# The setup of a decoder trunk on one core: token tiles and the first two projections by halves of the tokens

## The chip, the cores and the metric

The kernel runs on one core of one Trainium2 chip. The metric is the device time of one execution in microseconds (us), taken as the median of several runs.

## The reference, cut to what matters

The model has 1024 tokens of width 1024 and two layers. Only its beginning matters here: the first RMSNorm and the first columns of the first projection, and the tables for the rotary positions.

```
def rmsnorm(x, g):
    y = x * lax.rsqrt(jnp.mean(x * x, axis=-1, keepdims=True) + NORM_EPS)
    return y * g
...
h = x
for l in range(DEPTH):
    u = rmsnorm(h, ln1_g[l])
    proj = u @ w_in[l]
    ...
    h = h + mixed @ w_out[l]
    u = rmsnorm(h, ln2_g[l])
    h = h + (silu(u @ w_ffn_gate[l]) * (u @ w_ffn_up[l])) @ w_ffn_down[l]
return rmsnorm(h, final_norm_g)
```

What is left out are the four mixers on the columns of `proj`, one of them with a rotary key at the angles positions * inv_freq.

## The kernel before, in words

The kernel holds the activations transposed: `h` is 128 partitions by 8 blocks of channels (`KT` = 8) by 1024 tokens. It is a list of stages with one part for each engine. A stage ends when SP, ScalarE, VectorE and TensorE have each added 1 to the semaphore `left`; GpSimd then clears the semaphores and opens the next stage (`open_next`, L179). SP, ScalarE and VectorE wait at that door. TensorE adds its 1 early and runs one more product of this stage (`third_ahead`) before it passes.

Products are made of single-pass matrix multiplies on split operands: the weights as `w_hi` and `w_lo`, the activations as `u_hi` and `u_lo`, three multiplies (hi*hi, hi*lo, lo*hi) for each block of channels k and each half of 512 tokens (`HALF`). A slot of weights is 128 columns of the projection; GpSimd splits it by two operations of 128x1024 (`split_slot`, L223 and L226).

The setup stage, the only one that the change touches, does this:

- SP (`setup_sp_part`) loads the constants, then the token tiles `x_in` 0 and 1 (128 tokens each, 512 KB), two weight slots, the token tiles 2 to 7 (L348), then a third weight slot; when all of `h` is written it stores `h` to memory (L356).
- TensorE (`setup_pe_part`) first makes the outer product of ones and positions (L509), then transposes each token tile by 8 transposes (L518) into one of two pairs of banks of its accumulator memory (PSUM); tile t waits until the copy of tile t-2 is out. Then it runs the products of slots 0 and 1 over all 1024 tokens (L240), k by k. At k = 4 of the second product it waits for `rs_diagonal` and multiplies it by ones (L529): that spreads the inverse norms of the tokens over the partitions. After the second product it adds to `left` and runs the third product.
- ScalarE (`setup_act_part`) copies each transposed tile from PSUM into `h` (L478), then makes `u_hi` = `h` times gain in 8 pieces of 128x1024 (L483), then the sums of squares of the tokens (L488) and their inverse roots (L493). After L529 it copies the spread norms to `rs` (L495) and makes the cosine and sine tables (L500, L502).
- VectorE (`setup_dve_part`) works in the order of its code: small steps on the lower bounds (L388 to L412), 23 small steps on `lam_work` (L432 to L443, each waiting for the one before), the 8 pieces of `u_lo` of 128x1024 (L296), the angle steps (L449 to L455), `rs_diagonal` (L458), and at the end one step on the rotary table (L462).
- GpSimd (`setup_pool_part`) splits slots 0 and 1 as they land, and slot 4 (the third) once the first product is done (`next_done`).

The next stage (`group_bd`) begins with three products in a row for TensorE; the first of them needs a split weight slot whose last step is VectorE's `w_lo` at L875, the sixth operation of VectorE in that stage.

Of the kernel before, what the change touches and what calls it, by code (L numbers as in the profile page):

```python
# [35 lines left out]
P = 128  # L36
# [44 lines left out]
def build(nc, x, positions, vec_table, w_in, w_uq, w_ukv, w_a, w_x, lb_logits, lam, w_out,  # L81
# [6 lines left out]
    with ctx:  # L88
# [42 lines left out]
        def at_r(name, kb, shape, dtype=F32):  # L131

            return nc.alloc_sbuf_tensor_at(name, shape, dtype, offset=R0 + kb * KB)
# [10 lines left out]
        def pair(p, rows=slice(0, P)):  # L144
            return ps[rows, 2 * p:2 * p + 2, :]

        def wide(ap):

            return ap.rearrange("p (b n) -> p b n", b=2)
# [142 lines left out]
        def norm_dve(dve, F, m, hi, lo, gain):  # L292

            _, _, hi_done, lo_done = F
            dve.wait_ge(hi_done, m + 1)
            nc.vector.scalar_tensor_tensor(lo, h[:, m, :], gain, hi.bitcast(F32), ALU.mult, ALU.subtract)\  # L296
                .then_inc(lo_done, 1)
# [16 lines left out]
        def ln1(m):  # L314
            return vecs[:, V_LN1 + m:V_LN1 + m + 1]
# [21 lines left out]
        PF = at_r("pos_float", 80, [1, S])  # L337
        AN = at_r("angle", 84, [64, S])
        RK = at_r("turns", 88, [64, S])
        def setup_sp_part(sp):  # L340
            sp.dma_start(CO[:, :], consts[:, :]).then_inc(small_loaded, 16)
            sp.dma_start(LMI[:, :], level_masks[:, :]).then_inc(small_loaded, 16)
            sp.dma_start(LW[:, 0, :], lb_logits[:, :]).then_inc(small_loaded, 16)
            sp.dma_start(LV[:, 0, :], lam[:, :]).then_inc(small_loaded, 16)
            sp.dma_start(PI_[:, :], positions[:, :]).then_inc(small_loaded, 16)
            sp.dma_start(vecs[:, :], vec_table[0:P, :]).then_inc(small_loaded, 16)
            for t in range(TT):
                sp.dma_start(XIN[t][:, :], x[t * P:(t + 1) * P, :]).then_inc(x_loaded[t], 16)  # L348
                if t == 1:
                    load_bd_slots(sp, 0)  # L350

            sp.wait_ge(slot_split, 1)
            load_third_slot(sp, 0)
            sp.wait_ge(h_written, TT)
            for k in range(KT):
                sp.dma_start(h_rows[k], h[:, k, :]).then_inc(h_moved, 16)  # L356
            sp.wait_ge(h_moved, 16 * KT)
# [10 lines left out]
        def setup_dve_part(dve):  # L368
# [47 lines left out]
            def turn(ins):  # L416
                nonlocal r
                r += 1
                ins.then_inc(rope_step, 1)
                dve.wait_ge(rope_step, r)  # L420

            c = 0

            def lam_next(ins):
# [17 lines left out]
            lam_next(nc.vector.scalar_tensor_tensor(v(4), v(4), 2.0, v(5), ALU.mult, ALU.add))  # L442
            lam_next(nc.vector.tensor_scalar(lbt[:, 3, :], v(4), -LRU_C, None, ALU.mult))  # L443

            for m in range(KT):
                norm_dve(dve, norm0, m, uhi[:, m, :], ulo[:, m, :], ln1(m))

            dve.wait_ge(pos_done, 1)
            turn(nc.vector.tensor_scalar(wide(AN[:, :]), pair(2, slice(0, 64)), CO[0:64, K_FREQ:K_FREQ + 1],  # L449
                                         None, ALU.mult))  # L450
            turn(nc.vector.tensor_scalar(RK[:, :], AN[:, :], 1.0 / (2 * math.pi), ROUND, ALU.mult, ALU.add))
            turn(nc.vector.tensor_scalar(RK[:, :], RK[:, :], ROUND, None, ALU.subtract))
            for part in (TWO_PI_1, TWO_PI_2, TWO_PI_3):
                turn(nc.vector.scalar_tensor_tensor(AN[:, :], RK[:, :], -part, AN[:, :], ALU.mult, ALU.add))
            turn(nc.vector.tensor_scalar(AN[:, :], AN[:, :], PI_BELOW, -PI_BELOW, ALU.min, ALU.max))  # L455

            dve.wait_ge(x_rs, 2)
            nc.vector.tensor_tensor(  # L458
                RD[:, :, :], XMS[:, :].rearrange("p (t o) -> p t o", o=1).broadcast_to([P, TT, P]),
# [5 lines left out]
        def setup_act_part(act):  # L465
            act.wait_ge(small_loaded, 96)
            nc.scalar.activation(LV[:, 1, :], LV[:, 0, :], ACT.Abs).then_inc(lam_soft, 1)
            act.wait_ge(lam_soft, 1)
            nc.scalar.activation(LV[:, 1, :], LV[:, 1, :], ACT.Exp, scale=-1.0).then_inc(lam_soft, 1)
            act.wait_ge(lb_step, 3)  # L470
            nc.scalar.activation(LW[:, 3, :], LW[:, 2, :], ACT.Exp).then_inc(ready0, 1)
            act.wait_ge(ready0, 5)
            act.wait_ge(lb_step, 15)
            nc.scalar.activation(LW[:, 7:10, :], LW[:, 7:10, :], ACT.Ln).then_inc(ready0, 1)
            for t in range(TT):

                act.wait_ge(proj_done, t + 1)
                nc.scalar.activation(  # L478
                    h[:, :, t * P:(t + 1) * P],
                    pair(t % 2).rearrange("p b (k t) -> p (b k) t", t=P), ACT.Copy).then_inc(h_written, 1)  # L480
            act.wait_ge(h_written, TT)
            for m in range(KT):
                nc.scalar.activation(uhi[:, m, :], h[:, m, :], ACT.Copy, scale=ln1(m)).then_inc(norm0[2], 1)  # L483
            for t in range(TT):
                act.wait_ge(x_loaded[t], 16)
                if t >= 2:
                    act.wait_ge(x_sq, t - 1)
                nc.scalar.activation(XSQ[t % 2][:, :], XIN[t][:, :], ACT.Square,  # L488
                                     accum_out=XMS[:, t:t + 1]).then_inc(x_sq, 1)
            act.wait_ge(x_sq, TT)  # L490
            nc.scalar.activation(XMS[:, :], XMS[:, :], ACT.Ln, scale=1.0 / D, bias=eps[:, 0:1]).then_inc(x_rs, 1)
            act.wait_ge(x_rs, 1)
            nc.scalar.activation(XMS[:, :], XMS[:, :], ACT.Exp, scale=-0.5).then_inc(x_rs, 1)  # L493
            act.wait_ge(ms_done, 1)
            nc.scalar.activation(wide(RS[:, :]), pair(3), ACT.Copy).then_inc(rs_part, 1)  # L495
            act.wait_ge(rope_step, 7)
            nc.scalar.activation(RK[0:32, :], AN[0:32, :], ACT.Abs).then_inc(act_step, 1)
            act.wait_ge(act_step, 1)

            nc.scalar.activation(RT[0:32, :], RK[0:32, :], ACT.Sin, scale=-1.0,  # L500
                                 bias=half_pi[0:32, 0:1]).then_inc(ready0, 1)
            nc.scalar.activation(RT[32:64, :], AN[32:64, :], ACT.Sin).then_inc(ready0, 1)  # L502

        def setup_pe_part(pe):
            pe.wait_ge(small_loaded, 96)
            pe.wait_ge(ready0, 3)
            pe.wait_ge(pos_ready, 1)
            for half in range(2):
                last = nc.tensor.matmul(ps[0:64, 4 + half, :], ones[0:1, 0:64],  # L509
                                        PF[0:1, half * HALF:(half + 1) * HALF], start=True, stop=True)  # L510
            last.then_inc(pos_done, 1)
            for t in range(TT):
                pe.wait_ge(x_loaded[t], 16)
                if t >= 2:
                    pe.wait_ge(h_written, t - 1)
                for k in range(KT):
                    b = 2 * (t % 2) + k // 4
                    last = nc.tensor.transpose(ps[:, b, (k % 4) * P:(k % 4 + 1) * P],  # L518
                                               XIN[t][:, k * P:(k + 1) * P], ident)
                last.then_inc(proj_done, 1)  # L520

            def before(k):
                pe.wait_ge(norm0[3], k + 1)

            def row_scales(k):
                if k == 4:
                    pe.wait_ge(rs_diag, 1)
                    for half in range(2):
                        last = nc.tensor.matmul(ps[:, 6 + half, :], ones[:, :],  # L529
                                                RD[:, half * 4:half * 4 + 4, :].rearrange("p t c -> p (t c)"),  # L530
                                                start=True, stop=True)
                    last.then_inc(ms_done, 1)

            pe.wait_ge(h_written, TT)
            pe.wait_ge(slot_split, 1)
            product(pe, 0, slot_lhs(0), u_rhs, KT, before).then_inc(next_done, 1)
            pe.wait_ge(slot_split, 2)
            pe.wait_ge(h_written, TT)

            def last_steps(k):  # L540
                row_scales(k)
                if k == KT - 1:
                    pe.wait_ge(slot_split, 3)
                    pe.wait_ge(rope_step, 1)

            product(pe, 2, slot_lhs(1), u_rhs, KT, last_steps).then_inc(left, 1)
            third_ahead(pe, 2)

        def third_ahead(pe, n):
# [2008 lines left out]
        norm0 = norm2  # L2558
        x_sq, x_rs, rs_diag, h_written = tokens_done, out_act, out_dve, h_loaded
        pos_ready, pos_done, ready0, rope_step = mix_hi, mix_lo, h_spilled, u_hi  # L2560
        lb_step, lam_soft, lam_step = u_dve, s_ready, w_hi
        stages = [(setup_sp_part, setup_pool_part, setup_pe_part, setup_act_part, setup_dve_part)]
        for l in range(DEPTH):
            for pr in range(PAIRS):
# [106 lines left out]
```

## Time and profile before

| what | us |
|---|---|
| median of 3 runs | 2577.46 |
| lowest and highest of the 3 | 2576.32, 2579.89 |
| the profiled execution, its own time | 2580.23 |
| its span in the trace | 2578.5 |
| setup stage, from the start of the span to the opening of the next | 56.2 |

The profile shows one execution. Times in its rows count from the start of its span. PE is TensorE's multiply, PEld its weight load, DVE is VectorE, ACT is ScalarE, POOL is GpSimd, SP issues the DMAs; a letter q behind an engine is its queue. In brackets stands how long the engine was idle before a row and what ended the wait.

### The profile page before, as it was taken

Reading aid. Unit: us, or ns where it says so; the run is one execution under the profiler, and the core shown is the slowest. Engines: PE = TensorE matmul, PEld = TensorE weight load, DVE = VectorE, ACT = ScalarE, POOL = GpSimd, SP = SyncE. Lnnn points to the kernel's source line nnn. Section 1 sums busy time; section 2 is a strip of 40 time slices with the busy share of each in tenths; the row PEclk is TensorE's granted clock in tenths of the full one; section 3 lists DMA queues with packets and bytes.
Section 4 is the critical chain, followed back from the end, with each engine's and each line's share of the span. In section 5 each row is a group of like instructions: output and inputs, shape, how many; then the busy total and the mean of one; then the engine's idle time right before and its main releaser. Section 6 shows DMA issues by size and latency. Waiting matters only on the chain.

```text
span 2578.5 us, 32132 instructions
## 1 busy us (share of the span) xinstructions
PE 2505.4 (97%) x12772; PEld 1983.6 (77%) x12772; DVE 1656.2 (64%) x1765; ACT 948.0 (37%) x1380; POOL 974.4 (38%) x547
## 2 busy tenths in 40 slices
PE   7999998999999999999999999899989999999998
PEld 6777775677788888888877777567778888888887
DVE  6887359547766666655677853875587666666554
ACT  6354147633433333100234341865243333331003
POOL 2000430335756455433520013220655645544333
PEclk9999999999999999999999999999999999999998
DMA  5110210032222222522220111001322222224221
GB/s 180 34 43 9 58 29 2 1 131 82 90 82 85 79 82 81 206 98 98 99 67 9 51 34 45 9 2 66 104 72 94 88 77 82 90 96 182 98 98 66
DMA packets 208295, 193.24 MB, mean 75 GB/s; under 512 B 31249, under 2 KB 180881, under 8 KB 208146
## 3 DMA queue, kind: packets, MB, share of 16 engines
q1 hardware_dynamic: 208146, 191.17, 22.8%
q8 instruction: 103, 1.69, 0.3%
q14 instruction: 46, 0.38, 0.0%
HBM read 147.11 MB, written 44.04 MB: 74 GB/s over the span
## 4 chain that ended last, share of the span: by engine, by line
PE 87%; DVE 7%; ACT 2%; issue 2%; POOL 1%; SPq 0%; DMA 0%; POOLq 0%; ACTq 0%; DVEq 0%
PE ps L240 40%; PE ps L2031 31%; PE ps L1440 2%; PE ps L671 2%; DVE sb_keep L1518 2%; PE ps L1463 2%; PE ps L1898 1%; PE ps L1452 1%; DVE u_lo L296 1%; PE ps L762 0%; PE ps L757 0%; PE ps L1499 0%; PE ps L1163 0%; PE ps L2288 0%; DVE rope_tmp L1299 0%
## 5 line engine op out<-in xcount | busy, mean ns | idle before, releaser
L2150 DVE TENSOR_TENSOR h<-ps,h 128x1024 f32<-128x1024 f32 x176 | 214.5, 1223 | 195.0 <-PE ps L240 192.2
L1995 POOL TENSOR_TENSOR w_a<-w_raw,w_a 128x512 fp32r<-128x512 f32 x110 | 178.0, 1627 | 351.0 <-ACT w_a L1985 351.0
L240 PE MATMUL ps<-u_hi,w_hi 128*128 128x512 f32 x896 | 294.4, 410 | 13.5 <-POOL w_lo L226 7.7
L240 PE MATMUL ps<-u_lo,w_hi 128*128 128x512 f32 x896 | 278.5, 392 | 0.0
L240 PE MATMUL ps<-u_hi,w_lo 128*128 128x512 f32 x896 | 278.4, 392 | 0.0
L2031 PE MATMUL ps<-u_b,w_a 128*128 128x512 f32 x1056 | 254.1, 390 | 0.0
L2031 PE MATMUL ps<-u_t,w_s 128*128 128x512 f32 x1056 | 246.7, 389 | 0.0
L223 POOL TENSOR_TENSOR w_hi<-w_raw,ones 128x1024 fp32r<-128x1024 f32 (+1 forms) x37 | 69.8, 1887 | 463.5 <-DMA w_raw<-w_in 218.9
L2031 PEld LDWEIGHTS ps<-u_b,w_a 128*128 128x128 f32 x1056 | 198.7, 188 | 41.4
L2031 PEld LDWEIGHTS ps<-u_t,w_s 128*128 128x128 f32 x1056 | 198.1, 188 | 41.5 <-POOL w_s L1995 0.3
L240 PEld LDWEIGHTS ps<-u_hi,w_hi 128*128 128x128 f32 x896 | 163.4, 190 | 58.1 <-issue 20.4
L240 PEld LDWEIGHTS ps<-u_hi,w_lo 128*128 128x128 f32 x896 | 169.3, 189 | 36.5
L240 PE MATMUL ps<-hidden_hi,down_hi 128*128 128x512 f32 x640 | 197.1, 389 | 0.0
L240 PEld LDWEIGHTS ps<-u_lo,w_hi 128*128 128x128 f32 x896 | 169.1, 189 | 36.4
L240 PE MATMUL ps<-hidden_lo,down_hi 128*128 128x512 f32 x640 | 197.1, 389 | 0.0
L240 PE MATMUL ps<-hidden_hi,down_lo 128*128 128x512 f32 x640 | 197.0, 389 | 0.0
L2120 ACT ACTIVATE hidden_hi<-hidden_back 128x1024 fp32r<-128x1024 f32 x44 | 44.9, 1055 | 353.9 <-PE ps L240 303.0
L2031 PE MATMUL ps<-u_t,w_hi 128*128 128x512 f32 x528 | 166.6, 397 | 5.9 <-DVE w_sum L2068 5.9
L2106 POOL TENSOR_TENSOR down_hi<-w_raw,ones 128x1024 fp32r<-128x1024 f32 x40 | 77.8, 1945 | 249.0 <-PE ps L240 203.2
L1995 POOL TENSOR_TENSOR w_s<-w_s_raw,w_s 128x512 fp32r<-128x512 f32 x110 | 163.9, 1506 | 7.6 <-ACT w_s L1985 7.6
L2055 ACT ACTIVATE hidden_gate<-hidden_gate 128x1024 f32<-128x1024 f32 x44 | 46.7, 1062 | 263.4 <-DVE hidden_gate L2083 263.4
L240 PEld LDWEIGHTS ps<-hidden_hi,down_hi 128*128 128x128 f32 x640 | 120.1, 188 | 25.3 <-POOL down_lo L2109 0.4
(378 smaller groups left out, 4904.6 us busy)
## 6 DMA issues: line engine op xcount, KB each, us to landing
w_raw<-w_gate SPq DMA_DIRECT2D x44, 512.0 KB, 3.7
w_raw<-w_up SPq DMA_DIRECT2D x44, 512.0 KB, 4.8
hidden_spill<-hidden_gate SPq DMA_DIRECT2D x44, 512.0 KB, 2.6
w_raw<-w_down SPq DMA_DIRECT2D x44, 512.0 KB, 4.4
hidden_back<-hidden_spill SPq DMA_DIRECT2D x44, 512.0 KB, 4.1
w_raw<-w_in SPq DMA_DIRECT2D x42, 512.0 KB, 3.9
h_spill<-h SPq DMA_DIRECT2D x32, 512.0 KB, 4.8
h<-h_spill SPq DMA_DIRECT2D x32, 512.0 KB, 7.0
```

Of the source, the lines that this page charges most:

```text
L223: nc.gpsimd.tensor_tensor(whi[i][:, 0:width], raw[i][:, 0:width], ones[:, 0:1].broadcast_to([P, width]), ALU.mult).then_inc(hi_split, 1)
L240: last = nc.tensor.matmul(ps[:, bank0 + half, :], a, b[:, half * HALF:(half + 1) * HALF], start=(k == order[0] and n == 0), stop=(k == ord ...
L671: last = nc.tensor.matmul(ps[:, 4 + 2 * (L % 2) + j, chunk * 64:(chunk + 1) * 64], KL[L % 2][rows, chunk * P:(chunk + 1) * P], QL[L % 2][r ...
L1440: nc.tensor.matmul(ps[:, 2 * j + a // HALF, 0:e - a], QH[p][0:96, j, q_at], KH[p][0:96, j, a:e], start=True, stop=True)
L1463: last = nc.tensor.matmul(ps[head_rows(j), 7, 0:P], v[:, i % PAIRS, b, head_rows(j)], pt[j][:, b, :], start=(b == 0), stop=(b == keys - 1))
L1518: nc.vector.tensor_tensor_scan(t, t, ones[:, 0:1].broadcast_to([P, n]), 1.0, ALU.mult, ALU.mult).then_inc(scan_done, 1)
L1995: nc.gpsimd.tensor_tensor(lo, src, hi.bitcast(F32), ALU.subtract).then_inc(w_lo, 1)
L2031: last = nc.tensor.matmul(ps[:, bank(i, name), :], x, y, start=new and k == 0 and n == 0, stop=k == 3 and n == 2, skip_group_check=True)
L2055: nc.scalar.activation(GA[:, :], GA[:, :], ACT.Silu).then_inc(silu_done, 1)
L2106: nc.gpsimd.tensor_tensor(hi[t][:, :], DRAW[t][:, :], ones[:, 0:1].broadcast_to([P, D]), ALU.mult).then_inc(down_hi, 1)
L2120: nc.scalar.activation(HIDH[b][:, t, :], HRAW[t][:, :], ACT.Copy).then_inc(hid_hi, 1)
L2150: nc.vector.tensor_tensor(wide(h[:, m, :]), pair(p), wide(h[:, m, :]), ALU.add)\
```

## The change

- The outer product for the positions (L509) is no longer the first work of TensorE but stands between the first and the second halves of the two products.
- The token tiles go to other bank pairs (2 and 3 in place of 0 and 1). Tiles 5 and 7 are copied into `h` by VectorE, the other six by ScalarE, as before.
- `u_hi` and `u_lo` are made by halves: first the first 512 tokens of all 8 blocks, then the second 512. The first halves need only tiles 0 to 3, and ScalarE makes them between its copies of tiles 3, 4 and 6.
- TensorE transposes tiles 0 to 5, then runs the first half of product 0, with the transposes of tile 6 ahead of k = 4 and those of tile 7 ahead of k = 6, then the first half of product 1, the positions, the second half of product 0 (which ends with `next_done`) and the second half of product 1. The wait for `rs_diagonal` with L529 moves from k = 4 of product 1 to k = 7 of its second half.
- VectorE's order becomes: lower bounds; `u_lo` first halves of k = 0 and 1; tile 5; k = 2 to 5; tile 7; k = 6 and 7; second halves of all k; angle steps; the `lam_work` steps; `rs_diagonal`. The `lam_work` steps move from ahead of `u_lo` to behind the angle steps.
- The count of matrix multiplies stays the same; nothing outside the setup stage changes.

```
+        DVE_TOKENS = (5, 7)
+        def token_pair(t):
+            return 2 + t % 2
+        def written(engine, t):
+            if t in DVE_TOKENS:
+                engine.wait_ge(h_copied, DVE_TOKENS.index(t) + 1)
+            else:
+                engine.wait_ge(h_written, sum(n not in DVE_TOKENS for n in range(t + 1)))
...
         def setup_dve_part(dve):
...
+            def low_part(m, half):
+                dve.wait_ge(norm0[2], KT * half + m + 1)
+                nc.vector.scalar_tensor_tensor(half_of(ulo, m, half), half_of(h, m, half), ln1(m),
+                                               half_of(uhi, m, half).bitcast(F32), ALU.mult, ALU.subtract)\
+                    .then_inc(norm0[3], 1)
+            def token_part(t):
+                to, at = token_copy(t)
+                dve.wait_ge(proj_done, t + 1)
+                nc.vector.tensor_copy(to, at).then_inc(h_copied, 1)
+            low_part(0, 0)
+            low_part(1, 0)
+            token_part(5)
+            for m in range(2, 6):
+                low_part(m, 0)
+            token_part(7)
+            for m in range(6, KT):
+                low_part(m, 0)
+            for m in range(KT):
+                low_part(m, 1)
+            dve.wait_ge(pos_done, 1)
...
-            for m in range(KT):
-                norm_dve(dve, norm0, m, uhi[:, m, :], ulo[:, m, :], ln1(m))
-            dve.wait_ge(pos_done, 1)
...
         def setup_act_part(act):
...
+            for t in range(4):
+                token_part(t)
+            written(act, 3)
+            for m in range(4):
+                high_part(m, 0)
+            token_part(4)
+            for m in range(4, 6):
+                high_part(m, 0)
+            token_part(6)
+            for m in range(6, KT):
+                high_part(m, 0)
+            all_written(act)
             for m in range(KT):
-                nc.scalar.activation(uhi[:, m, :], h[:, m, :], ACT.Copy, scale=ln1(m)).then_inc(norm0[2], 1)
+                high_part(m, 1)
...
         def setup_pe_part(pe):
...
+            for t in range(6):
+                tokens(t)
             pe.wait_ge(slot_split, 1)
-            product(pe, 0, slot_lhs(0), u_rhs, KT, before).then_inc(next_done, 1)
+            half_product(0, 0, first_half)
             pe.wait_ge(slot_split, 2)
+            half_product(1, 0, lambda k: None)
+            all_written(pe)
+            pe.wait_ge(pos_ready, 1)
...
+            half_product(0, 1, second_half).then_inc(next_done, 1)
+            half_product(1, 1, last_steps).then_inc(left, 1)
             third_ahead(pe, 2)
```

Left out behind the waits for `pos_done` are the seven angle steps, and behind the wait for `pos_ready` the outer product for the positions. `first_half` waits for the `u_lo` piece of its k and issues tiles 6 and 7, and `last_steps` waits at k = 7 for the third slot, the angle and `rs_diagonal`, and then issues L529.

## Rows read from the trace of the kernel before

**Rows 1.** Chain that ended last, first 90 us: start us, us, what.

```profile
45.18 3.66 PE ps L529 x4
...
55.24 0.86 POOLq L179
...
64.02 1.15 DVE w_lo L875
...
65.30 11.14 PE ps L240 x48
```

**Rows 2.** Timeline of VectorE, 8.2 to 23.4 us.

```profile
16.58 0.16 DVE L412 TENSOR_TENSOR lower_bound<-lb_work,lower_bound 128x4 f32<-128x4 f32 x1
16.78 2.22 DVE L432 TENSOR_SCALAR lam_work<-lam_work 128x4 f32<-128x4 f32 x1
19.04 0.17 DVE L433 TENSOR_SCALAR lam_work<-lam_work 128x4 f32<-128x4 f32 x1
```

**Rows 3.** Timeline of VectorE, 23.4 to 56 us.

```profile
23.45 9.66 DVE L296 SCALAR_TENSOR_TENSOR u_lo<-h,vectors,u_hi 128x1024 fp32r<-128x1024 f32 x8
33.02 1.27 DVE L449 TENSOR_SCALAR angle<-ps,constants 64x1024 f32<-64x1024 f32 x1
34.32 0.69 DVE L451 TENSOR_SCALAR turns<-angle 64x1024 f32<-64x1024 f32 x1
35.05 0.68 DVE L452 TENSOR_SCALAR turns<-turns 64x1024 f32<-64x1024 f32 x1
35.76 5.31 DVE L454 SCALAR_TENSOR_TENSOR angle<-turns,angle 64x1024 f32<-64x1024 f32 x3
41.10 2.76 DVE L455 TENSOR_SCALAR angle<-angle 64x1024 f32<-64x1024 f32 x1
43.90 1.23 DVE L458 TENSOR_TENSOR rs_diagonal<-x_mean_sq,constants 128x1024 f32<-128x1024 f32 x1
```

**Rows 4.** Timeline of GpSimd, 0 to 60 us.

```profile
16.60 2.38 POOL L226 TENSOR_TENSOR w_lo<-w_raw,w_hi 128x1024 fp32r<-128x1024 f32 x1
37.62 2.37 POOL L223 TENSOR_TENSOR w_hi<-w_raw,ones 128x1024 fp32r<-128x1024 f32 x1 [18.64 <-PE ps L240]
40.07 3.25 POOL L226 TENSOR_TENSOR w_lo<-w_raw,w_hi 128x1024 fp32r<-128x1024 f32 x1
```

**Rows 5.** Timeline of ScalarE, 11 to 22 us, its copies of tiles 2 and 3.

```profile
14.92 1.94 ACT L478 ACTIVATE h<-ps 128x1024 f32<-128x1024 f32 x2 [0.36 <-PE ps L518]
```

**Rows 6.** DMA issues in 10.7 to 11 us, token tile 7: KB each, us to landing; its issue.

```profile
x_in<-x SPq DMA_DIRECT2D x1, 512.0 KB, 8.5
...
10.68 0.43 SPq L348 DMA_DIRECT2D x_in<-x  x1
```

**Rows 7.** Timeline, 0 to 70 us: a VectorE operation of 128x512, and TensorE's rows.

```profile
6.25 3.64 PE L509 MATMUL ps<-pos_float,ones 1*64 1x512 f32 x4 [6.25 <-DVE pos_float L376]
...
9.82 5.95 PE L518 MATMUL ps<-constants,x_in 128*128 128x128 f32 x32
...
18.36 1.98 PE L518 MATMUL ps<-constants,x_in 128*128 128x128 f32 x16 [0.29 <-ACT h L478]
...
64.55 0.61 PE L240 MATMUL ps<-u_hi,w_lo 128*128 128x512 f32 x2
...
69.45 0.69 DVE L891 TENSOR_TENSOR f<-cum 128x512 f32<-128x512 f32 x1
```

**Rows 8.** Busy time by stretch: us, PE, PEld, DVE, ACT, POOL (instructions), PEclk, DMA share, GB/s.

```profile
24.88:28.00 3.12, 3.12 (x7) 2.45 (x8) 3.12 (x3) 3.12 (x4) 0.00 (x0) 0.50 1.02 415
...
42.98:45.18 2.20, 0.00 (x0) 0.00 (x1) 2.11 (x2) 0.00 (x0) 0.34 (x1) 0.99 0.00 0
45.18:48.50 3.32, 3.32 (x5) 1.51 (x5) 0.00 (x0) 0.00 (x0) 0.00 (x0) 0.50 0.00 0
```

**Rows 9.** Groups of instructions by line and shape, 0 to 56 us.

```profile
L488 ACT ACTIVATE x_sq<-x_in 128x1024 f32<-128x1024 f32 x8 | 8.3, 1049 | 0.0
```

More of the change, by code:

```diff
@@ L339, in build, with all_written, half_of, token_copy @@
         RK = at_r("turns", 88, [64, S])
+        DVE_TOKENS = (5, 7)
[6 more added lines that the diff above has]
+                engine.wait_ge(h_written, sum(n not in DVE_TOKENS for n in range(t + 1)))
+        def all_written(engine):
+            written(engine, TT - 2)
+            written(engine, TT - 1)
+        def half_of(t, k, half):
+            return t[:, k, half * HALF:(half + 1) * HALF]
+        def token_copy(t):
+            return h[:, :, t * P:(t + 1) * P], pair(token_pair(t)).rearrange("p b (k t) -> p (b k) t", t=P)
         def setup_sp_part(sp):
@@ L353, in setup_sp_part @@
             load_third_slot(sp, 0)
-            sp.wait_ge(h_written, TT)
+            all_written(sp)
             for k in range(KT):
@@ L420, in turn @@
                 dve.wait_ge(rope_step, r)
+            def low_part(m, half):
[18 more added lines that the diff above has]
+            dve.wait_ge(pos_done, 1)
+            turn(nc.vector.tensor_scalar(wide(AN[:, :]), pair(2, slice(0, 64)), CO[0:64, K_FREQ:K_FREQ + 1],
+                                         None, ALU.mult))
+            turn(nc.vector.tensor_scalar(RK[:, :], AN[:, :], 1.0 / (2 * math.pi), ROUND, ALU.mult, ALU.add))
+            turn(nc.vector.tensor_scalar(RK[:, :], RK[:, :], ROUND, None, ALU.subtract))
+            for part in (TWO_PI_1, TWO_PI_2, TWO_PI_3):
+                turn(nc.vector.scalar_tensor_tensor(AN[:, :], RK[:, :], -part, AN[:, :], ALU.mult, ALU.add))
+            turn(nc.vector.tensor_scalar(AN[:, :], AN[:, :], PI_BELOW, -PI_BELOW, ALU.min, ALU.max))
             c = 0
@@ L443, in setup_dve_part @@
             lam_next(nc.vector.tensor_scalar(lbt[:, 3, :], v(4), -LRU_C, None, ALU.mult))
-            for m in range(KT):
-                norm_dve(dve, norm0, m, uhi[:, m, :], ulo[:, m, :], ln1(m))
-            dve.wait_ge(pos_done, 1)
[L449 to L455, printed above, removed]
             dve.wait_ge(x_rs, 2)
@@ L474, in setup_act_part, with token_part, high_part @@
             nc.scalar.activation(LW[:, 7:10, :], LW[:, 7:10, :], ACT.Ln).then_inc(ready0, 1)
-            for t in range(TT):
+            def token_part(t):
+                to, at = token_copy(t)
                 act.wait_ge(proj_done, t + 1)
[L478 to L481, printed above, removed]
+                nc.scalar.activation(to, at, ACT.Copy).then_inc(h_written, 1)
+            def high_part(m, half):
+                nc.scalar.activation(half_of(uhi, m, half), half_of(h, m, half), ACT.Copy, scale=ln1(m))\
+                    .then_inc(norm0[2], 1)
+            for t in range(4):
[10 more added lines that the diff above has]
+            all_written(act)
             for m in range(KT):
-                nc.scalar.activation(uhi[:, m, :], h[:, m, :], ACT.Copy, scale=ln1(m)).then_inc(norm0[2], 1)
+                high_part(m, 1)
             for t in range(TT):
@@ L506, in setup_pe_part, with tokens, half_product, first_half @@
             pe.wait_ge(ready0, 3)
[L507 to L512, printed above, removed]
+            def tokens(t):
                 pe.wait_ge(x_loaded[t], 16)
                 if t >= 2:
-                    pe.wait_ge(h_written, t - 1)
+                    written(pe, t - 2)
                 for k in range(KT):
-                    b = 2 * (t % 2) + k // 4
-                    last = nc.tensor.transpose(ps[:, b, (k % 4) * P:(k % 4 + 1) * P],
+                    last = nc.tensor.transpose(ps[:, 2 * token_pair(t) + k // 4, (k % 4) * P:(k % 4 + 1) * P],
                                                XIN[t][:, k * P:(k + 1) * P], ident)
                 last.then_inc(proj_done, 1)
-            def before(k):
-                pe.wait_ge(norm0[3], k + 1)
-            def row_scales(k):
-                if k == 4:
+            def half_product(n, half, before_k):
+                lhs = slot_lhs(n)
+                for k in range(KT):
+                    before_k(k)
+                    lh, ll = lhs(k)
+                    rh, rl = half_of(uhi, k, half), half_of(ulo, k, half)
+                    for part, (a, b) in enumerate(((lh, rh), (lh, rl), (ll, rh))):
+                        last = nc.tensor.matmul(ps[:, 2 * n + half, :], a, b, start=(k == 0 and part == 0),
+                                                stop=(k == KT - 1 and part == 2))
+                return last
+            def first_half(k):
+                if k in (4, 6):
+                    tokens(6 + (k - 4) // 2)
+                pe.wait_ge(norm0[3], k + 1)
+            def second_half(k):
+                pe.wait_ge(norm0[3], KT + k + 1)
+            def last_steps(k):
+                if k == KT - 1:
+                    pe.wait_ge(slot_split, 3)
+                    pe.wait_ge(rope_step, 1)
                     pe.wait_ge(rs_diag, 1)
@@ L532, in row_scales @@
                     last.then_inc(ms_done, 1)
-            pe.wait_ge(h_written, TT)
+            for t in range(6):
+                tokens(t)
             pe.wait_ge(slot_split, 1)
-            product(pe, 0, slot_lhs(0), u_rhs, KT, before).then_inc(next_done, 1)
+            half_product(0, 0, first_half)
             pe.wait_ge(slot_split, 2)
[L538 to L546, printed above, removed]
+            half_product(1, 0, lambda k: None)
+            all_written(pe)
+            pe.wait_ge(pos_ready, 1)
+            for half in range(2):
+                last = nc.tensor.matmul(ps[0:64, 4 + half, :], ones[0:1, 0:64],
+                                        PF[0:1, half * HALF:(half + 1) * HALF], start=True, stop=True)
+            last.then_inc(pos_done, 1)
+            half_product(0, 1, second_half).then_inc(next_done, 1)
+            half_product(1, 1, last_steps).then_inc(left, 1)
             third_ahead(pe, 2)
@@ L2560, in build @@
         pos_ready, pos_done, ready0, rope_step = mix_hi, mix_lo, h_spilled, u_hi
-        lb_step, lam_soft, lam_step = u_dve, s_ready, w_hi
+        lb_step, lam_soft, lam_step, h_copied = u_dve, s_ready, w_hi, w_lo
         stages = [(setup_sp_part, setup_pool_part, setup_pe_part, setup_act_part, setup_dve_part)]
```

## The prediction

> **What bounds the kernel now.** TensorE is busy for nearly the whole span, and nothing behind the setup stage changes: the question is when its unbroken work begins. I read the chain of work that ended last over the first 90 us, then VectorE's timeline. The chain shows L529 at 45.18, the door at 55.24 to 56.1, VectorE's `w_lo` (L875) ending at 65.17, and TensorE's first product of the next stage at 65.30 [rows 1]. Two paths meet there. TensorE's own third product ends at 64.55 + 0.61 = 65.16 [rows 7], 0.1 us before. So a later door moves everything behind it, and an earlier one gains only if TensorE's setup work ends earlier too. The door hangs on `rs_diagonal` (L458), which ends at 43.90 + 1.23 = 45.13 [rows 3]; from there to TensorE's start at 65.30 it is 20.2 us of fixed steps (L529, ScalarE's tables, the door, the steps to `w_lo`).
>
> What sets 45.13? VectorE runs without a gap from 16.58 on [rows 2, 3]. In it are stalls that show as long operations: L432 works on 4 columns yet takes 2.22 us, against 0.17 for L433, and ends at 19.00, just behind a GpSimd operation (16.60 + 2.38) [rows 2, 4]. Either engine waits while the other runs. The same happens at L454 and L455 [rows 3] beside the split of the third slot [rows 4].
>
> **The change, part by part, on VectorE**, whose order sets the door. TensorE gets its pieces from it.
>
> *Start.* Before, the first free moment behind L412 was 16.60 + 2.38 = 18.98 [rows 4]. The first half piece of `u_lo` reads two operands from SBUF, so it meets the same block: start 18.98. Its input is there: before, tile 3 was copied at 14.92 + 1.94 = 16.86 [rows 5]; without the early L509 the transposes may start at the lower clock and cost up to 0.9 us more, still under 18.98 with one `u_hi` half behind it (some 0.6, half of a copy's 0.97 and a little).
>
> *Size of a half piece.* 9.66 / 8 = 1.21 for a whole one [rows 3], so 0.60 at least; a VectorE operation of 128x512 takes 0.69 [rows 7]. I take 0.65; 16 make 10.4 in place of 9.66. *A tile copy on VectorE* reads 1024 columns from PSUM; the nearest row is L449, 1.27 [rows 3]. ScalarE paid 0.97 [rows 5], but ScalarE has slack and VectorE has none. Two copies: 2.5 us added.
>
> *The waits.* Halves 0 and 1 end at 20.3, tile 5 at 21.55, halves 2 to 5 at 24.15. TensorE runs k = 3 from 22.9, then tile 6 (1.98 / 2 = 0.99 [rows 7]), k = 4 and 5 (six multiplies of 11.14 / 48 = 0.232 [rows 1], 1.4 us) and tile 7: done at 27.0. VectorE waits 24.15 to 27.1, **3 us**. Copy of tile 7 to 28.4; halves 6 and 7 to 29.7; eight second halves (5.2) to 34.9. TensorE has sat idle from 27.0 to 29.0. An idle stretch of 2.2 us (42.98 to 45.18) was followed by a granted clock of 0.50, which is 1.2 GHz, for 3.3 us; so was the one before 24.88, for 3.1 us, in which 7 multiplies were done [rows 8]. I take the clock as low from 29.0 to 32.1: 30 multiplies (k = 6, 7 and the first half of product 1) end at 32.1 + 23 x 0.232 = 37.4. At full clock they would end at 35.9. The positions (L509, 3.64 at the lower clock [rows 7], so 1.8) end at 39.3. VectorE waits from 34.9 to 39.3, **4.4 us**.
>
> *Angle steps:* 1.30 + 0.73 + 0.71 + 3 x 1.25 + 0.7 = 7.2 without a block, to 46.6. The second half of product 0 ends at 39.3 + 24 x 0.232 = 44.9 and releases GpSimd's split of the third slot. Before, that split stretched L454 by 5.31 - 3 x 1.25 = 1.5 and L455 by 2.76 - 0.7 = 2.1 [rows 3]; I take the same 3.6 (0 if it fell into VectorE's idle time; 4.3, both operations whole, at most). *Lam steps:* L433 to L443 fill 19.04 to 23.45, 22 steps of 0.20 [rows 2, 3]; 23 make 4.6. *`rs_diagonal`:* 1.25. Sum: 46.6 + 3.6 + 4.6 + 1.25 = **56.1, against 45.13: 11.0 us later**.
>
> Counted as work alone: from 18.98 VectorE needs 10.4 + 2.5 + 7.2 + 3.6 + 4.6 + 1.25 = 29.6, to 48.5, so 3.4 us later even without a wait; the waits bring the other 7.6. What the change saves VectorE is nothing: the 2 us that L432 lost beside GpSimd are now lost waiting for that block to end.
>
> **The other engines.** TensorE starts multiplying at 19.65 in place of 24.88 and no longer stands at 6.25 for L509. That is real, but it arrives at k = 7 of the last half at about 49.8 and stands there until 56.1, at the lower clock afterwards as before. Its third product ends at 65.17 + 11.0 - 21 x 0.232 = 71.3 (21 multiplies fewer lie behind L529 than before). The door, 11.0 later, lets `w_lo` end at 76.2. TensorE now idles 4.9 us there, where before it had no gap, and starts the next stage at the lower clock: 7 multiplies in 3.1 us in place of 1.6, **1.5 us** more. ScalarE's second `u_hi` halves start at 28.4 and end near 33.5, the squares 8.3 later [rows 9], near 42, and their inverse roots well before 55: hidden. SP's store of `h` waits for tile 7's copy, 28.4 in place of 21.40, 7 us later with a door 11 us later, and it did not end last before: hidden too. Tile 7 is issued at 10.68 and lands 8.5 us later, at 19.2 [rows 6]. So the token tiles have all landed before the first half product starts at 19.65: there is next to no arrival left to work beside, only the transposes and copies of tiles 6 and 7.
>
> **Sum:** 11.0 + 1.5 = 12.5 us. The profiled execution had 2580.23 us (span 2578.5, 1.7 around it) and would have 2592.7; it lies 2.8 above the median of 2577.46, within the spread of the three. Against the median: 2577.46 + 12.5 = **2590.0**.
>
> **A rule weighed.** Rows 2 and 3 show VectorE without a gap from 16.58 to 45.13. The Trainium skill, "Perfetto Trace Analysis", section "Optimizing Scalar/DVE Operations", says that breaking up instructions helps where ScalarE and VectorE aren't saturated but cause bubbles elsewhere, and that with VectorE saturated work should move to ScalarE. By the first rule TensorE's bubble before 24.88 shrinks, which is rival A; by the second the two copies alone, back on ScalarE, would save 2.5 us of the 12.5.
>
> **Rivals.**
> *A, not slower: TensorE's earlier start carries through.* If TensorE bounded the stage, its end would count: positions to 37.7 at full clock, two half products to 48.8, L529 1.4, third product 11.1: 61.3 against 65.17, a gain of 3.9 us (2573.6). It decides once `rs_diagonal` is out by 61.3 - 20.2 = 41.1. For it: the gap of 4.5 us before 24.88 goes. Against it: VectorE's work alone ends at 48.5. If its block and waits both vanished, it would end at 45.0, 0.1 early, and the time would be 2577. Chance 0.08.
> *B, slower, but by less:* the third slot's split costs VectorE nothing (-3.6), TensorE keeps its clock over its gaps (-1.6 at the positions, -1.5 at the next stage). All three: 12.5 - 6.7 = 5.8, 2583.3; one or two: 2585 to 2588.5. Chance 0.22, of which a few hundredths lie under the bound below.
> *C, slower by more:* TensorE stays at the lower clock from 19.65 on, since it only trickles: k at 1.35 and a tile at up to 1.8 us bring tile 7 from 27.0 to 31, so 3.9 more: 2593.9. Chance 0.10.
> *D: the stage has another order or wait than I read* and the time leaves 2583 to 2595 upwards. Chance 0.03.
> *The forecast itself,* 2588.5 to 2592: 0.57.
>
> **How the numbers follow.** The range takes in the forecast, C and most of B: 2583.5 to 2594.5. About 0.2% (5 us) is what a measurement of this kernel can tell from no change. Slower by more than that: 0.57 + 0.20 + 0.10 + 0.03 = 0.90. Within it: 0.02 of B and 0.05 of A, 0.07. Faster: 0.03.
>
> **What would show it.** Right: L458 ends near 56 in the changed trace; VectorE idle before the copy of tile 7 (3 us, released by L518) and before L449 (4 us, released by L509); the door near 67; TensorE idle some 5 us before the next stage's first product; a granted clock of 0.5 behind each of TensorE's gaps; multiplies beginning at 19.7. Wrong: L458 at 49 or before (then the waits are not there), a door before 62, or no gap of TensorE between the third product and L875. The forecast falls altogether if the first multiply of the next stage stands before 66.

## The result, and the profile after

The changed kernel takes 2591.94 us (median of 4 runs, 2591.04 to 2594.83) against 2578.68 for the kernel before in the same number of runs: 13.3 us more. The recorded ratio of the runs is 1.0054 with a 95% interval of 1.0041 to 1.0066 (the two medians alone give 1.0051). The profiled execution has 2591.87 us with a span of 2590.1, so 11.6 more than the profiled one before.

VectorE's timeline of the changed kernel, in place of [rows 2, 3]; the columns are start, us, engine, line, operation, and in brackets the idle time before it and what ended it:

```profile
16.49 0.16 DVE L433 TENSOR_TENSOR lower_bound<-lb_work,lower_bound 128x4 f32<-128x4 f32 x1
18.41 1.69 DVE L445 SCALAR_TENSOR_TENSOR u_lo<-h,vectors,u_hi 128x512 fp32r<-128x512 f32 x2 [1.76 <-ACT u_hi L521]
20.02 1.21 DVE L452 COPY h<-ps 128x1024 f32<-128x1024 f32 x1
21.15 2.73 DVE L445 SCALAR_TENSOR_TENSOR u_lo<-h,vectors,u_hi 128x512 fp32r<-128x512 f32 x4
26.78 1.22 DVE L452 COPY h<-ps 128x1024 f32<-128x1024 f32 x1 [2.90 <-PE ps L566]
27.92 6.71 DVE L445 SCALAR_TENSOR_TENSOR u_lo<-h,vectors,u_hi 128x512 fp32r<-128x512 f32 x10
39.30 1.28 DVE L466 TENSOR_SCALAR angle<-ps,constants 64x1024 f32<-64x1024 f32 x1 [4.68 <-PE ps L609]
...
46.74 1.83 DVE L485 TENSOR_SCALAR lam_work<-lam_work 128x4 f32<-128x4 f32 x1
48.60 0.18 DVE L486 RECIPROCAL lam_work<-lam_work 128x4 f32<-128x4 f32 x1
48.82 2.23 DVE L487 TENSOR_TENSOR lam_work<-lam_work 128x4 f32<-128x4 f32 x1
...
54.88 1.23 DVE L498 TENSOR_TENSOR rs_diagonal<-x_mean_sq,constants 128x1024 f32<-128x1024 f32 x1
```

Read it from the brackets. Before, there were none between 16.58 and 45.13. Now VectorE stands 1.76 us until ScalarE has made the first `u_hi` piece, 2.90 us for TensorE's transposes of tile 7 and 4.68 us for the positions, and two steps of 4 columns take 1.83 and 2.23 us. `rs_diagonal` ends at 56.11 in place of 45.13.

GpSimd's timeline shows what those two steps stood beside, and its bracket shows that the split began when the second half of product 0 was done (L577):

```profile
46.65 1.90 POOL L223 TENSOR_TENSOR w_hi<-w_raw,ones 128x1024 fp32r<-128x1024 f32 x1 [27.77 <-PE ps L577]
48.62 2.40 POOL L226 TENSOR_TENSOR w_lo<-w_raw,w_hi 128x1024 fp32r<-128x1024 f32 x1
```

The chain that ended last, in place of [rows 1]:

```profile
56.25 3.77 PE ps L595 x4
...
66.42 0.86 POOLq L179
...
75.21 1.15 DVE w_lo L942
76.49 13.29 PE ps L240 x48
```

TensorE's timeline at the same place (idle 4.56 us ahead of the next stage's first product), which had no such bracket before:

```profile
71.31 0.61 PE L240 MATMUL ps<-u_hi,w_lo 128*128 128x512 f32 x2
76.49 1.19 PE L240 MATMUL ps<-u_hi,w_hi 128*128 128x512 f32 x2 [4.56 <-DVE w_lo L942]
```

From `rs_diagonal` to the first product it is 76.49 - 56.11 = 20.4 us, against 20.2 before: of the delay of 11.2 us, 11.0 were made ahead of `rs_diagonal`. Then the 48 multiplies take 13.29 in place of 11.14. Busy time by stretch of the changed kernel (columns as in rows 8) shows why in its last line, and two more stretches at the lower clock (the first line is the gap ahead of the first of them):

```profile
26.70:28.70 2.00, 0.04 (x1) 0.00 (x0) 1.92 (x3) 0.67 (x2) 0.00 (x0) 1.00 0.00 0
...
29.90:33.00 3.10, 3.10 (x9) 2.34 (x8) 3.10 (x6) 3.10 (x6) 0.00 (x0) 0.50 1.02 408
...
40.20:43.30 3.10, 3.10 (x9) 2.35 (x8) 2.97 (x4) 3.04 (x7) 0.00 (x0) 0.50 0.01 4
...
76.49:81.10 4.61, 4.61 (x11) 3.64 (x12) 4.34 (x10) 2.08 (x3) 0.00 (x0) 0.50 0.48 117
```

The granted clock is 0.50, 1.2 GHz, in each of the three: from 29.9 and from 76.49 behind a gap of TensorE (1.97 and 4.56 us), from 40.2 without one. At 90 us the changed kernel is 11.2 + 2.15 = 13.3 us behind. That is the difference of the medians. The two profiled executions end 11.6 apart, since the one before lies 1.6 us above its median and the changed one at its own; in which stage the 1.7 us went was not traced.

### The profile page after: what moved, and what is told of

Same layout as the page of the kernel before. It is cut to its first block, busy times and chain, and to the rows that moved or that the text cites. A ratio compares the mean times of both kernels' runs of the same rounds, so it can differ in the third digit from the quotient of the medians.

```text
span 2590.1 us, 32150 instructions
## 1 busy us (share of the span) xinstructions
PE 2504.3 (97%) x12772; PEld 1982.6 (77%) x12772; DVE 1657.4 (64%) x1775; ACT 948.3 (37%) x1386; POOL 973.0 (38%) x547
## 4 chain that ended last, share of the span: by engine, by line
PE 86%; DVE 8%; issue 2%; ACT 2%; POOL 1%; DMA 1%; SPq 0%; POOLq 0%; ACTq 0%; DVEq 0%
PE ps L240 40%; PE ps L2098 30%; PE ps L1507 2%; DVE sb_keep L1585 2%; PE ps L738 2%; PE ps L1530 2%; PE ps L1965 1%; PE ps L1519 1%; PE ps L829 0%; PE ps L577 0%; PE ps L824 0%; PE ps L1566 0%; PE ps L1230 0%; DVE rope_tmp L1366 0%; DVE mla_q L1364 0%
## 5 line engine op out<-in xcount | busy, mean ns | idle before, releaser
L240 PE MATMUL ps<-u_hi,w_hi 128*128 128x512 f32 x864 | 283.3, 409 | 13.8 <-POOL w_lo L226 8.1
L240 PE MATMUL ps<-u_lo,w_hi 128*128 128x512 f32 x864 | 268.5, 392 | 0.0
L240 PE MATMUL ps<-u_hi,w_lo 128*128 128x512 f32 x864 | 268.0, 392 | 0.0
L240 PEld LDWEIGHTS ps<-u_hi,w_hi 128*128 128x128 f32 x864 | 156.8, 189 | 56.1 <-issue 19.2
L240 PEld LDWEIGHTS ps<-u_hi,w_lo 128*128 128x128 f32 x864 | 163.1, 189 | 35.3
L240 PEld LDWEIGHTS ps<-u_lo,w_hi 128*128 128x128 f32 x864 | 163.0, 189 | 35.0
L240 PEld LDWEIGHTS ps<-hidden_lo,down_hi 128*128 128x128 f32 x640 | 120.1, 188 | 25.0
```

Of the source, the lines that this page charges most:

```text
L240: last = nc.tensor.matmul(ps[:, bank0 + half, :], a, b[:, half * HALF:(half + 1) * HALF], start=(k == order[0] and n == 0), stop=(k == ord ...
```

## The experiments

Two theories stood against each other. **V:** VectorE's order sets the door; the price is its two copies, its two waits and GpSimd's block. **T:** TensorE's own order, its low clock and its late positions set it. Nine kernels were run. The ratio is always against the kernel before, run on the same chip; "first product" is the start of the next stage's first multiply in the trace (65.30 before, 76.49 changed), "48 multiplies" the time of that product and "idle" TensorE's gap ahead of it.

| run | `rs_diagonal` ends | first product | idle | 48 multiplies | ratio (95% interval) |
|---|---|---|---|---|---|
| changed kernel | 56.11 | 76.49 | 4.56 | 13.29 | 1.0054 (1.0041 to 1.0066) |
| e1, lam steps last | 49.84 | 68.47 | 4.97 | 12.74 | 1.0021 (1.0012 to 1.0031) |
| e2, positions first | 50.76 | 70.86 | 4.89 | 12.74 | 1.0033 (1.0021 to 1.0045) |
| e3, copies on ScalarE | 51.97 | 71.95 | 4.88 | 12.76 | 1.0033 (1.0020 to 1.0046) |
| e4, tiles 6 and 7 together | 52.94 | 73.31 | 3.70 | 12.56 | 1.0041 (1.0026 to 1.0056) |
| e5, split behind `rs_diagonal` | 50.76 | 70.02 | 1.25 | 11.16 | 1.0028 (1.0017 to 1.0040) |
| e6, gap filled | 54.39 | 74.76 | 1.31 | 11.16 | 1.0040 (1.0025 to 1.0055) |
| e7, combined | 45.05 | 60.48 | 2.84 | 12.78 | 0.9990 (0.9981 to 0.9999) |
| e8, combined and filled | 42.88 | 60.50 | 0 | 11.15 | 0.9988 (0.9979 to 0.9997) |
| e9, combined without halves | 44.41 | 63.23 | 1.63 | 11.14 | 0.9997 (0.9988 to 1.0006) |

One thing must be known to read the table. Up to VectorE's wait for the positions, e1, e5 and e6 run the same instructions as the changed kernel, yet their L466 starts at 37.67 to 37.73 and not at 39.30. The difference is the clock: all four have TensorE's gap of 2.0 us ahead of 28.7, but of them only the changed kernel's profiled execution has the low clock from 29.9 to 33.0. In e6 (columns as above) it stays high:

```profile
28.65:37.60 8.95, 8.95 (x35) 5.99 (x35) 5.91 (x9) 8.95 (x17) 0.00 (x0) 1.00 1.00 406
```

So 1.6 us of the rows belong to the execution, not to the kernel. I compare e1 and e3 to e5 with e6, whose `rs_diagonal` (54.39) is the changed kernel's at the high clock, and e2, which had the low one (0.52 from 30 to 33 us), with the changed kernel's profiled execution.

### e1: the lam steps behind `rs_diagonal`

```
+            dve.wait_ge(x_rs, 2)
+            nc.vector.tensor_tensor(
+                RD[:, :, :], XMS[:, :].rearrange("p (t o) -> p t o", o=1).broadcast_to([P, TT, P]),
...
             dve.wait_ge(lam_soft, 2)
...
             lam_next(nc.vector.tensor_scalar(lbt[:, 3, :], v(4), -LRU_C, None, ALU.mult))
-            dve.wait_ge(x_rs, 2)
-            nc.vector.tensor_tensor(
-                RD[:, :, :], XMS[:, :].rearrange("p (t o) -> p t o", o=1).broadcast_to([P, TT, P]),
...
             dve.wait_ge(ready0, 8)
```

> The changed kernel with its 23 lam_work steps moved behind rs_diagonal, where VectorE waits for ScalarE's tables. Theory V (VectorE's order sets the door): rs_diagonal, which ended at 56.1 us, ends near 47.8 (4.6 of steps and 3.7 of GpSimd's block leave its path); TensorE reaches L529 only at 51.0, so the spread norms come at 53 and the next stage's first product at 69.5 in place of 76.5. Time 7 us below the changed kernel, 6 above the kernel before. Theory T (TensorE's own order, its low clock and its late positions, cost the time): TensorE's work and order are the same, so the first product stays within 1 us of 76.5.

Measured: `rs_diagonal` ends 54.39 - 49.84 = 4.6 us earlier than in e6, which is the 23 steps; the first product is 8.0 us earlier than in the changed kernel's trace. Against e6 it is 6.3: the other 1.7 us are L529, which ran at the higher clock here (1.97 us, where e6's took 3.75). Theory T, which expected no move beyond 1 us, is out. `rs_diagonal` was expected at 47.8, because the 3.7 us of GpSimd's block were to leave its path, and they didn't: at the higher clock the split came at 43.45 in place of 46.65 and met L472 and `rs_diagonal` themselves, as VectorE's timeline shows:

```profile
44.24 2.27 DVE L472 TENSOR_SCALAR angle<-angle 64x1024 f32<-64x1024 f32 x1
46.54 3.29 DVE L475 TENSOR_TENSOR rs_diagonal<-x_mean_sq,constants 128x1024 f32<-128x1024 f32 x1
```

Against 0.69 and 1.23 without a block that is 3.6 us: the block moves, it does not go.

### e2: the positions first, the first angle step in VectorE's idle time

```
+            pe.wait_ge(pos_ready, 1)
+            for half in range(2):
+                last = nc.tensor.matmul(ps[0:64, half, :], ones[0:1, 0:64],
...
             for t in range(6):
                 tokens(t)
             pe.wait_ge(slot_split, 1)
+            pe.wait_ge(rope_step, 1)
...
+            dve.wait_ge(pos_done, 1)
+            turn(nc.vector.tensor_scalar(wide(AN[:, :]), pair(0, slice(0, 64)), CO[0:64, K_FREQ:K_FREQ + 1],
+                                         None, ALU.mult))
             low_part(0, 0)
```

Both are taken out at their old places.

> The changed kernel with the positions' outer product back at TensorE's start (banks 0 and 1) and VectorE's first angle step ahead of its first u_lo piece, where it was idle. Theory V: the wait of 4.7 us before the angle and 1.3 us of step go, rs_diagonal ends near 50.1, the next stage's first product begins between 68.6 and 70.5; time 6 to 8 us below the changed kernel. Theory T: TensorE has 1.9 us less between its halves, so 1.9 us below the changed kernel.

Measured: `rs_diagonal` at 50.76, 5.4 us earlier (6.0 expected; tile 7 came 0.7 us later), the first product 5.6 us earlier. T's 1.9 is out. At 70.86 the first product lies just outside the 68.6 to 70.5 expected. The two ratios are 0.0021 apart, 5.4 us, a little less than the 6 to 8 expected of the time. By the rows the wait for the positions counted with its full length.

### e3 and e4: the copies back, and tile 7 sooner

```
-        DVE_TOKENS = (5, 7)
+        DVE_TOKENS = ()
...
-            token_part(5)
...
-            token_part(7)
...
             token_part(4)
+            token_part(5)
...
+            token_part(7)
             all_written(act)
```

> The changed kernel with tiles 5 and 7 copied by ScalarE again, all else by halves as changed. Theory V: 2.5 us of copies leave VectorE, of which 1.5 to 3.5 come through (TensorE's idle gap at tile 7 closes partly): first product of the next stage at 73 to 75. Theory T: VectorE's copies are beside the path; 0 to 1 us.

Measured: `rs_diagonal` 54.39 - 51.97 = 2.4 us earlier than in e6, the first product 2.8. That is the length of the two copies (1.21 and 1.23), and it shows as two waits of TensorE for VectorE's pieces: 0.73 and 1.98 us in e6, nothing and 0.26 here. VectorE lost its wait of 2.90 us for tile 7 as well, but that brought nothing more: it now stood for ScalarE's pieces (0.76, 1.56 and 1.05 us) and still 1.95 us for the positions. Against the changed kernel's trace the first product is 4.5 us earlier, at 71.95, before the 73 to 75 expected, because the low clock ahead of the positions is missing here, as it is in e6.

```
-                if k in (4, 6):
-                    tokens(6 + (k - 4) // 2)
+                if k == 4:
+                    tokens(6)
+                    tokens(7)
```

> The changed kernel with TensorE's transposes of tiles 6 and 7 both ahead of k = 4. Theory V: VectorE's wait for tile 7 shrinks from 2.9 by about 1.1 us, and rs_diagonal comes 1 us earlier (55.0); time 1 us below the changed kernel, hardly to be told from it in the times, but to be seen in the rows. Theory T: the same work in another order, no change.

Measured: 54.39 - 52.94 = 1.45 us earlier than in e6 (1.1 expected), 3.2 against the changed kernel's trace, again with the clock. "No change", as T had it, is out by the rows. VectorE's wait for tile 7 fell from 2.90 to 1.50 us. The times of e4 and the changed kernel can't be told apart (their intervals overlap).

### e5: GpSimd's split behind `rs_diagonal`

```
             pool.wait_ge(next_done, 1)
+            pool.wait_ge(rs_diag, 1)
             split_slot(pool, 4, 2, 0)
...
-                    pe.wait_ge(slot_split, 3)
...
                     last.then_inc(ms_done, 1)
+                    pe.wait_ge(slot_split, 3)
```

> The changed kernel with GpSimd's split of the third slot held back until rs_diagonal is done, and TensorE's wait for that slot behind L529. Theory V (a GpSimd operation and a VectorE operation on SBUF data exclude each other, 3.7 us on VectorE's path): rs_diagonal at 52.4 in place of 56.1, first product of the next stage at 72.8, 3.7 us below the changed kernel. Rival: the long lam steps had another cause, then rs_diagonal stays at 56.1.

Measured: from the first angle step to the end of `rs_diagonal` it takes 50.76 - 37.67 = 13.1 us, against 54.39 - 37.68 = 16.7 in e6 and 56.11 - 39.30 = 16.8 in the changed kernel. The block costs 3.6 to 3.7 us, and the split alone does it: the other half of the edit, TensorE's wait behind L529, touches nothing ahead of `rs_diagonal`. The value of 52.4 was missed because it assumed the low clock. The first product, at 70.02 in place of 72.8, is 4.7 us before e6's: 3.6 of the block and 1.1 of L529, which took 2.64 us in place of 3.75.

### e6: the gap filled

```
+                if stage == 1:
+                    for n in range(4):
+                        nc.tensor.matmul(ps[:, 6, :], ones[:, :], RS[:, 0:HALF], start=True, stop=True)
                 pe.wait_ge(bank_free[1], 1)
```

> The changed kernel with four matrix multiplies of ones by rs (full precision, 512 columns, into a bank that is overwritten later) in TensorE's gap of 4.6 us ahead of the next stage's first product: work added, nothing taken away. Theory V with its term for the clock: the first product stays at 76.5, its 48 multiplies take 11.1 us in place of 13.3, time 2 us below the changed kernel. Rival (the gap costs only its own length): 13.3 us as before, or the added work delays the product.

Measured, on TensorE's timeline (each full-precision multiply shows as two) and then the chain of waits:

```profile
69.86 3.60 PE L758 MATMUL ps<-rs,ones 128*128 128x512 f32 x8
74.76 0.70 PE L240 MATMUL ps<-u_hi,w_hi 128*128 128x512 f32 x2 [1.31 <-DVE w_lo L945]
```

```profile
74.76 11.16 PE ps L240 x48
```

With 1.31 us of idle time in place of 4.56, the 48 multiplies take 11.16 in place of 13.29: work added, 2.1 us of the stage gained. The table bears it out over all traces: behind 2.84 us of idle time or more the product takes 12.56 to 13.29 us (six traces), behind 1.63 us or less 11.14 to 11.16 (four). The time of the whole kernel (1.0040 against 1.0054) is too coarse to show it alone.

### e7 and e8: all of it together

e7 joins e1, e2 and e3, moves L529's work into the third product at k = 1, lets ScalarE make its sine tables ahead of the copy of `rs`, and its squares of tiles 0 and 1 in its early gap. The halves stay.

```
             half_product(1, 1, last_steps).then_inc(left, 1)
-            third_ahead(pe, 2)
+            product(pe, 4, slot_lhs(2), u_rhs, KT, row_scales).then_inc(ahead_done, 1)
...
-            act.wait_ge(ms_done, 1)
-            nc.scalar.activation(wide(RS[:, :]), pair(3), ACT.Copy).then_inc(rs_part, 1)
...
             nc.scalar.activation(RT[32:64, :], AN[32:64, :], ACT.Sin).then_inc(ready0, 1)
+            act.wait_ge(ms_done, 1)
+            nc.scalar.activation(wide(RS[:, :]), pair(3), ACT.Copy).then_inc(rs_part, 1)
...
             for t in range(4):
                 token_part(t)
+                if t == 1:
+                    square(0)
+                    square(1)
```

`row_scales` waits for `rs_diagonal` and issues L529's two multiplies at k = 1.

> All that the runs so far point to, with the halves kept: lam steps behind rs_diagonal, positions first and the first angle step in VectorE's idle time, tiles 5 and 7 on ScalarE, L529 moved into the third product (k = 1), ScalarE's sine tables ahead of its copy of rs, the squares of tiles 0 and 1 in ScalarE's early gap. Theory V: rs_diagonal at 42.6 to 46.3 (with GpSimd's block), door near 52, first product of the next stage at 60 to 62 against 65.3 in the kernel before; time 2 to 4 us below the kernel before. Theory T: TensorE's own work ends near 57, so a little more. If the halves cost something that the rows have not shown, the time stays at or above the kernel before.

Measured: first product at 60.48, ratio 0.9990. VectorE never waits for the positions; TensorE, idle for 2.84 us ahead of the first product, paid the low clock (48 multiplies in 12.78 us). The door still hung on VectorE: ScalarE's copy of `rs` ended at 49.14, but VectorE came to its step on the rotary table (L500) only behind the lam steps, and the door followed its end at 50.33.

```profile
48.11 1.03 ACT L562 ACTIVATE rs<-ps 128x1024 f32<-128x1024 f32 x1 [1.75 <-PE ps L604]
49.59 0.74 DVE L500 TENSOR_SCALAR rope<-rope,constants 32x1024 f32<-32x1024 f32 x1
```

So the lam steps are behind `rs_diagonal` and still ahead of something that the door needs; to put that step ahead of them would bring 1.2 us at most (50.33 - 49.14) and was not tried. e8 adds two multiplies to the gap, as in e6:

```
+                    for n in range(2):
+                        nc.tensor.matmul(ps[:, 6, :], ones[:, :], RS[:, 0:HALF], start=True, stop=True)
```

> The combined version (first product of the next stage at 60.5 us behind a gap of 2.8 us, its 48 multiplies in 12.8 us) with two added multiplies of ones by rs in that gap, as in the filled gap before. Theory V with the clock's term: 48 multiplies in 11.1 us, 1.6 us below the combined version, about 4 us (0.16%) below the kernel before. Rival: no difference from the combined version.

Its chain of waits:

```profile
39.37 2.43 POOL w_hi L223
...
45.16 0.96 PE ps L583 x3
46.12 1.37 PE ps L240 x6
47.49 1.72 PE ps L604 x4
49.21 9.57 PE ps L240 x42
58.78 1.72 PE ps L768 x4
60.50 11.15 PE ps L240 x48
```

11.15 us, as expected. The chain runs through TensorE only because L768, the added work, fills the gap to its end: TensorE's own work ended at 58.78 and VectorE's `w_lo` at 60.33, so without L768 the product would have begun behind `w_lo`, as e7's did at 60.48. The median is 2575.88 against 2578.97, 3.1 us below the kernel before (ratio 0.9988, interval 0.9979 to 0.9997); against e7 no difference is settled by the ratios.

### e9: the same order without halves

The kernel before with three things of e7: the lam steps behind `rs_diagonal`, the sine tables ahead of `rs`, L529 inside the third product.

```
             def row_scales(k):
-                if k == 4:
+                if k == 1:
...
-                row_scales(k)
...
-            third_ahead(pe, 2)
+            product(pe, 4, slot_lhs(2), u_rhs, KT, row_scales).then_inc(ahead_done, 1)
```

> The kernel before, whole tiles and whole u pieces, with only three things of the combined version: the lam steps behind rs_diagonal, ScalarE's sine tables ahead of its copy of rs, L529 inside the third product (k = 1). If the gain of the combined version comes from VectorE's and ScalarE's order alone and nothing from the halves, the first product of the next stage begins at 60.5 to 61.5 and the time is that of the combined version, 2 to 3 us below the kernel before. If the earlier multiplying by halves brings something of its own, it begins later than 62.5 and the time is at most 1.5 us below the kernel before.

Measured: first product at 63.23, later than 62.5, ratio 0.9997: no gain that can be told. In its chain the door is late because L529 waits for its place in TensorE's order:

```profile
50.32 1.73 PE ps L529 x4
```

It began at 50.32 although `rs_diagonal` was out at 44.41; in e8, where multiplying starts at 20.3 and not at 24.2, the same work ran at 47.49, and the first product came 2.7 us earlier. How much of that is the earlier start itself is open. e9's multiplies began at the low clock behind their gap of 3.78 us, and it lasted long in this execution, a granted clock of 0.50 from 24.16 to 30.00:

```profile
24.16 1.19 PE L240 MATMUL ps<-u_hi,w_hi 128*128 128x512 f32 x2 [3.78 <-DVE u_lo L296]
...
28.57 1.05 PE L240 MATMUL ps<-u_hi,w_lo 128*128 128x512 f32 x2
...
30.66 0.62 PE L240 MATMUL ps<-u_hi,w_lo 128*128 128x512 f32 x2
```

Half of these 5.84 us is 2.9, as much as the whole difference; the kernel before had 3.1 us of low clock there [rows 8], a cost of 1.6, and with that the first product would have come near 61.9, between the two ranges expected (an estimate from these rows). So the halves may gain here mainly by closing the gap in front of the multiplies, and e8 has e2's order, the two early squares and the filled gap besides. What is measured is the whole: in the same series all 11 runs of e8 (2575.03 to 2576.87 us) lie below all 11 of e9 (2577.57 to 2579.82), 2.4 us in the median. Its parts were not separated.

## Why the prediction was right

*What bounds.* "The door hangs on `rs_diagonal`" held: 11.0 us later there, 11.2 at the first product, and e1, e2, e3 and e5, which touch only what lies ahead of `rs_diagonal`, each moved the first product with it. The two moves differ by 0.3 to 0.4 us in e2 and e3 and by 1.7 and 1.1 in e1 and e5, where L529 ran at the higher clock in whole or in part.

*The sum.* Predicted end of `rs_diagonal` 56.1, measured 56.11. To meet it that closely is luck: e6, with the same instructions up to there, had 54.39. Its terms: copies 2.5 (2.4 by e3, which took out VectorE's wait for tile 7 too); wait for tile 7 3 us (2.90); wait for the positions 4.4 (4.68; up to 5.4 with the step beside it, by e2); lam steps 4.6 (4.6 by e1); GpSimd's block 3.6 (3.7 by e5). The half pieces were sized at 0.65 and took 0.67; the start of the first, taken as 18.98, was 18.41, and the pair ended 0.2 us sooner than assumed. The block hit two lam steps and not the angle steps, since the split came at 46.65 and not 44.9, held up by the fall of the clock from 40.2 to 43.3, which the prediction did not have. The place was wrong and the size right: the block cost 3.6 to 3.7 us whether it met L454 and L455 (before), two lam steps (here) or L472 and `rs_diagonal` (e1).

*The clock.* The term ahead of the positions (1.6 us) was right for this execution. Behind the same gap the low clock came in e2 too and stayed away in e1, e5 and e6: it is a chance, not a constant. The prediction had this as part of rival B. The term at the door was 1.5 and measured 2.15 (13.29 - 11.14); e6 took it away by filling the gap. It was too small because the low clock lasted 4.6 us there, not the 3.1 of [rows 8].

*Rival A* could not happen as put, since VectorE's work alone was too long; e7 and e8 show what it needed. There the first product is at 60.5, where A had put TensorE's own end at 61.3, but even there TensorE's own work ended first (2.84 us of idle time in e7) and VectorE's `w_lo` last.

*The rule weighed.* The second rule (the Trainium skill, "Perfetto Trace Analysis", section "Optimizing Scalar/DVE Operations": with VectorE saturated, moving some work to ScalarE may make sense) was to save 2.5 us with the two copies; the trace of e3 agrees with 2.4.

*Rival C*, the clock low from 19.65 on, did not occur: tile 7 was through by 26.7. *D* found nothing.

*The time.* Forecast 2590.0 for a median of 2577.46, so 12.5 us more; measured 13.3. The door's clock explains 0.65 of the 0.8 between them.

## What to carry to other kernels

Before feeding one engine earlier, ask which engine's order sets the end of the stage, and count every microsecond that the edit adds to that one: here TensorE began 5 us sooner and the stage ended 11 us later, because VectorE got two copies and two waits for TensorE while work nobody was waiting for (the lam steps) stood ahead of what everybody waited for. Move such work behind the critical step first, and look what it now stands ahead of (e7). With that done the version that also starts earlier was the fastest (e8 against e9, 2.4 us), though how much of this the start itself brings is not shown. A wait added to a full queue can cost its whole length, even if the engine waited for is the one meant to profit (5.4 us with its step in e2, 1.4 in e4). But such costs don't simply add: e3 freed VectorE of 2.90 us of waiting and 2.4 of copies, and 2.4 came through, because other waits took up the rest.

## What the runs showed of the hardware that I had not expected

- After the same idle gap of 2.0 us and the same instructions, TensorE's granted clock fell to 0.50 about a microsecond after work had resumed (29.9 to 33.0) in the changed kernel and stayed at 1.00 in e1, e5 and e6; e2, behind the same gap, had 0.52 from 30 to 33. Ahead of the next stage's first product it was less a matter of chance: after gaps of 2.84 to 4.97 us the 48 multiplies were slow in six traces of six (12.56 to 13.29 us), after 1.25 us (e5), 1.31 (e6) and 1.63 (e9) they were not (11.14 to 11.16).
- The clock also fell without any gap: from 40.2 to 43.3, one microsecond after the positions' outer product (operands of one row, not 128; 37.34 to 39.27), while TensorE multiplied without pause. In e1, e3, e4, e5 and e6 the same product left the clock high.
- GpSimd's two operations of 128x1024 stretched two VectorE steps on 4 columns (1.83 and 2.23 us in place of 0.17) by as much as two steps on 1024 columns (2.27 and 3.29 us in place of 0.69 and 1.23, in e1): 3.7 and 3.6 us.
